# Norm factors from logarithm and exponential on ScalarE, with the table loads called ahead, and a first k tile handed over by itself

## The diff under test

In `root`, ScalarE now takes Ln of sum plus epsilon into `MS`, waits for it, and takes Exp of minus half of that straight into the factor (`RN`, `RM` or `RH`). VectorE's reciprocal goes; its Newton step stays. Three operations on one column (`table_of`) are added on ScalarE, which call for Gelu ahead of the wait for `z`, for Sigmoid after the gelus, and for Ln after the gates `SG1`; each also waits for itself. In `residual`, the first pair of k tiles is made one tile at a time, with a signal each, so that the signal `raw` counts five steps and not four, and `rows` waits accordingly. `stay_warm` ahead of `fi` 0 goes from 22 to 16 matmuls.

```diff
--- before.py
+++ after.py
@@ -313,6 +313,7 @@
         bn, ag, lnr, lnm = column("bn", 6), column("ag", 2), column("lnr", 1), column("lnm", 1)
         dsk, eye16 = column("dsk", PAIRS), column("eye16", C)
         msq, rstd = column("msq", 2), column("rstd", 1)
+        spare = column("spare", 1)
         cnt = at("cnt", [P, KW, POOL_MAX], 123.75)
         RN = at("RN", [P, NKEY], 122.5)
         MS = at("MS", [P, NKEY], 190)
@@ -565,11 +566,13 @@
                 for i in range(n):
                     mm(psum(key)[:, 0:N1], panel(PANEL[key])[:, i % KD, :], x[:, i % KD, :], start=True, stop=True)
 
-            def rows(t, a=0, b=N1, ready=None, each=1):
+            def rows(t, a=0, b=N1, ready=None, each=1, split=False):
 
                 def tile(k):
-                    if ready is not None and k % each == 0:
-                        pe.wait_ge(ready, k // each + 1)
+                    if ready is not None and split and k < 2:
+                        pe.wait_ge(ready, k + 1)
+                    elif ready is not None and k % each == 0:
+                        pe.wait_ge(ready, k // each + 1 + int(split))
                     return t[:, k, a:b]
                 return tile
 
@@ -787,9 +790,9 @@
                 sums_follow("n1", i, N1, NORM["mix"]["sq"])
             sums_follow("n1", 4, N1, NORM["mix"]["sq"])
 
-            stay_warm(("fi", 0), 22, MG)
+            stay_warm(("fi", 0), 16, MG)
             for i in range(16):
-                wide(("fi", i), PANEL["fi", i], 0, KD, N1, rows(xh1, ready=NORM["pre1"]["raw"], each=2))
+                wide(("fi", i), PANEL["fi", i], 0, KD, N1, rows(xh1, ready=NORM["pre1"]["raw"], each=2, split=True))
                 if i == 1:
                     mean_square(("n2", 0), SQ, N1, NORM["pre1"]["sq"], (4, 4))
             for i in range(4):
@@ -810,7 +813,7 @@
 
             stay_warm(("cx", 0), 14, HID)
             for i in range(2):
-                wide(("cx", i), PANEL["cx", i], 0, KD, N1, rows(xg2, ready=NORM["pre2"]["raw"], each=2))
+                wide(("cx", i), PANEL["cx", i], 0, KD, N1, rows(xg2, ready=NORM["pre2"]["raw"], each=2, split=True))
             mean_square(("n4", 0), SQ, N1, NORM["pre2"]["sq"], (4, 4))
             for i in range(2):
                 wide(("bx", i), PANEL["bx", i], 0, KD, N1, rows(xg2))
@@ -889,10 +892,15 @@
                 ins.then_inc(achain, 1)
                 act.wait_ge(achain, chain[0])
 
-            def root(n_key, name, n):
+            def root(n_key, name, n, dst):
 
                 filled(act, (n_key, 0))
-                A(MS[:, 0:n], psum((n_key, 0))[:, 0:n], ACT.Sqrt, bias=eps).then_inc(NORM[name]["rt"], 1)
+                after(A(MS[:, 0:n], psum((n_key, 0))[:, 0:n], ACT.Ln, bias=eps))
+                A(dst[:, 0:n], MS[:, 0:n], ACT.Exp, scale=-0.5).then_inc(NORM[name]["rt"], 1)
+
+            def table_of(func):
+
+                after(A(spare, eps, func))
 
             act.dma_start(lam[:, 0:3, :].rearrange("p n a -> p (n a)"), io["ssm"][:, 0:3 * PAIRS]).then_inc(lam_in, 16)
 
@@ -958,7 +966,7 @@
                     A(SQN[:], XN[:], ACT.Square, scale=1.0 / 32).then_inc(xn_sq, 1)
                 u_out(t - 4)
                 x_high(t)
-            root("n0", "win", NKEY)
+            root("n0", "win", NKEY, RN)
             for t in range(TAU - 4, TAU):
                 u_out(t)
 
@@ -1055,6 +1063,7 @@
                 else:
                     after(ins)
             gate(7)
+            table_of(ACT.Gelu_apprx_tanh)
             filled(act, ("z", 0))
             for b in range(2):
                 src = psum(("z", 0), 2)[:, W4 * b:W4 * b + 2 * N1].rearrange("p (f t h) -> p f t h", f=2, t=TAU)
@@ -1064,6 +1073,7 @@
                         ins.then_inc(evicted[BANK["z", 0]], 1)
                     else:
                         ins.then_inc(z_ready, 1)
+            table_of(ACT.Sigmoid)
             for i in range(2):
                 filled(act, ("gl", i))
                 A(SG1[:, 2 * i:2 * i + 2, :], tiles(("gl", i), N1), ACT.Sigmoid).then_inc(evicted[BANK["gl", i]], 1)
@@ -1087,9 +1097,10 @@
                 for h in range(2):
                     act.wait_ge(NORM[before]["x"], h + 1)
                     A(SQ[:, 4 * h:4 * h + 4, :], x[:, 4 * h:4 * h + 4, :], ACT.Square, scale=1.0 / 32).then_inc(NORM[name]["sq"], 1)
+            table_of(ACT.Ln)
             for i in range(4):
                 post("wo", i, "mix", "mix_post")
-            root("n1", "mix", N1)
+            root("n1", "mix", N1, RM)
             pre("pre1", "mix", x1)
             for i in range(16):
                 filled(act, ("fi", i))
@@ -1097,12 +1108,12 @@
                     act.wait_ge(hid_ready, i - 1)
                 A(R[i % 2][:], tiles(("fi", i), N1), ACT.Relu).then_inc(evicted[BANK["fi", i]], 1)
                 if i == 1:
-                    root("n2", "pre1", N1)
+                    root("n2", "pre1", N1, RH)
             for i in range(4):
                 post("fo", i, "mlp", "mlp_post")
-            root("n3", "mlp", N1)
+            root("n3", "mlp", N1, RM)
             pre("pre2", "mlp", x2)
-            root("n4", "pre2", N1)
+            root("n4", "pre2", N1, RH)
 
             def evict(key, dst, func, n):
                 filled(act, key)
@@ -1169,7 +1180,6 @@
                 filled(dve, (n_key, 0))
                 t, r = MS[:, 0:n], dst[:, 0:n]
                 dve.wait_ge(NORM[name]["rt"], 1)
-                link(nc.vector.reciprocal(r, t))
                 STT(t, psum((n_key, 0))[:, 0:n], RMS_EPS, r, ALU.add, ALU.mult).then_inc(evicted[BANK[n_key, 0]], 1)
                 freed(dve, (n_key, 0))
                 link(STT(t, t, -0.5, r, ALU.mult, ALU.mult))
@@ -1397,9 +1407,9 @@
                 dve.wait_ge(NORM[name]["og"], 8)
                 dve.wait_ge(NORM[following]["gain"], 2)
                 for i in range(4):
-                    sl = slice(2 * i, 2 * i + 2)
-                    link(TT(Og[:, sl, :], Og[:, sl, :], over_k(RM[:], 2, N1), ALU.mult))
-                    TT(xg[:, sl, :], xg[:, sl, :], Og[:, sl, :], ALU.add).then_inc(NORM[following]["raw"], 1)
+                    for sl in ((slice(0, 1), slice(1, 2)) if i == 0 else (slice(2 * i, 2 * i + 2),)):
+                        link(TT(Og[:, sl, :], Og[:, sl, :], over_k(RM[:], sl.stop - sl.start, N1), ALU.mult))
+                        TT(xg[:, sl, :], xg[:, sl, :], Og[:, sl, :], ALU.add).then_inc(NORM[following]["raw"], 1)
                 dve.wait_ge(NORM[name]["o"], 4)
                 for h in range(2):
                     sl = slice(4 * h, 4 * h + 4)
```

## The computation

```python
def rmsnorm(x, g):
    xf = x.astype(jnp.float32)
    y = xf * lax.rsqrt(jnp.mean(xf * xf, axis=-1, keepdims=True) + RMS_EPS)
    return (y * g.astype(jnp.float32)).astype(x.dtype)
...
        h = rmsnorm(x, norm_mix_pre[l])
        proj = h @ w_in[l]
...
        x = x + rmsnorm(merged @ w_out[l], norm_mix_post[l])
        h = rmsnorm(x, norm_mlp_pre[l])
        f = jnp.square(jax.nn.relu(h @ w_ff_in[l])) @ w_ff_out[l]
        x = x + rmsnorm(f, norm_mlp_post[l])
```

## Where the time went without the edit

| | |
|---|---|
| runs | 496.22, 497.24 and 499.97 us; median 497.24 us |
| profiled execution | 496.7 us, its span on the slowest core 494.5 us |
| spans of the 8 cores | 490.7 to 494.5 us, mean granted clock 0.988 to 0.996 |
| busy on the slowest core | TensorE 467.9 us (95%), VectorE 207.9, ScalarE 135.3, GpSimd 121.3 |

### Profiler output for the unedited kernel

How to read it: one execution, slowest core, us unless ns; L and a number is a source line. 1 busy time by engine, 2 the same in 40 slices (tenths; PEclk the granted TensorE clock), 3 DMA queues, 4 the chain that set the end, 5 groups by cost and what they waited for, 6 DMA issues and landing times.

```text
span 494.5 us, 9932 instructions; the slowest of 8 cores (490.7 to 494.5 us)
## 1 busy us (share of the span) xinstructions
PE 467.9 (95%) x3698; PEld 442.2 (89%) x3698; DVE 207.9 (42%) x310; ACT 135.3 (27%) x265; POOL 121.3 (25%) x174
## 2 busy tenths in 40 slices
PE   1899999997999999999999999998999999999995
PEld 0678898996899899899999999997969999999994
DVE  4856998989994120632222000006354210000384
ACT  4745221885372303210110011102021013010322
POOL 2558998879970100010000000000000000000000
PEclk9999999999999899999999999999999999999999
DMA  7986148204389897257789977773687989898821
GB/s 217 284 267 207 37 129 299 85 2 171 107 77 335 250 311 259 87 185 280 275 232 327 348 260 260 276 258 133 210 299 266 331 293 311 262 357 285 312 99 44
DMA packets 24705, 111.62 MB, mean 226 GB/s; under 512 B 6507, under 2 KB 10452, under 8 KB 12500
## 3 DMA queue, kind: packets, MB, share of 16 engines
q1 hardware_dynamic: 23932, 110.34, 67.3%
q10 hardware_dynamic: 728, 0.65, 0.7%
HBM read 108.65 MB, written 1.15 MB: 222 GB/s over the span
## 4 chain that ended last, share of the span: by engine, by line
PE 79%; DVE 13%; issue 3%; DMA 2%; ACT 1%; DVEq 0%; SPq 0%; POOLq 0%; ACTq 0%
PE acc L558 46%; PE acc L803 13%; PE acc L616 3%; PE acc L622 3%; PE acc L619 3%; DMA raw<-in_panels 2%; PE acc L583 2%; PE acc L689 1%; PE acc L823 1%; DVE W L1330 1%; DVE tr L1329 1%; DVE W L1326 1%; PE acc L654 1%; DVE tr L1325 1%; PE acc L760 1%
## 5 line engine op out<-in xcount | busy, mean ns | idle before, releaser
L558 PEld LDWEIGHTS acc<-xh,raw 128*128 128x128 f32 x1280 | 149.7, 191 | 2.3 <-issue 2.3
L558 PE MATMUL acc<-xh,raw 128*128 128x128 f32 (+1 forms) x1280 | 150.7, 280 | 0.9 <-DVE xh L1402 0.9
L803 PE MATMUL acc<-HID,raw 128*128 128x144 f32 x512 | 63.2, 286 | 0.0
L803 PEld LDWEIGHTS acc<-HID,raw 128*128 128x128 f32 x512 | 62.9, 190 | 0.0
L558 PE MATMUL acc<-XN,raw 128*128 128x144 f32 x320 | 41.4, 290 | 0.5 <-DVE V L412 0.5
L558 PEld LDWEIGHTS acc<-XN,raw 128*128 128x128 f32 x320 | 40.3, 193 | 1.4 <-issue 1.3
L1172 DVE RECIPROCAL RM<-MS 128x144 f32<-128x144 f32 x2 | 2.1, 1053 | 82.6 <-ACT MS L895 82.6
L616 PE MATMUL acc<-WUH,XPH 128*128 128x512 f32 x64 | 19.7, 428 | 11.0 <-ACT WUH L921 11.0
L1533 POOL TENSOR_TENSOR rstd<-rstd,half_neg 128x1 f32<-128x1 f32 x1 | 0.6, 564 | 119.9 <-DVE rstd L1515 119.9
L1533 POOL TENSOR_TENSOR lnr<-lnr,half_neg 128x1 f32<-128x1 f32 x1 | 0.6, 577 | 106.8 <-DVE lnr L1442 106.8
L616 PEld LDWEIGHTS acc<-WUH,XPH 128*128 128x128 f32 x64 | 12.4, 199 | 14.8 <-issue 12.6
(11 more groups left out here) (336 smaller groups left out, 741.9 us busy)
## 6 DMA issues: line engine op xcount, KB each, us to landing
raw<-in_panels SPq DMA_DIRECT2D x94, 1024.0 KB, 6.1
xp<-in_x_strided SPq DMA_DIRECT2D x8, 512.0 KB, 11.7
XN<-in_x_window SPq DMA_DIRECT2D x1, 1088.0 KB, 9.6
raw<-in_panels SPq DMA_DIRECT2D x2, 512.0 KB, 8.5
b_scr<-brow ACTq DMA_DIRECT2D x1, 612.0 KB
xres<-in_x_window SPq DMA_DIRECT2D x1, 576.0 KB, 5.1
wst<-in_w_s SPq DMA_DIRECT2D x1, 512.0 KB, 9.8
fin<-in_final_row SPq DMA_DIRECT2D x1, 512.0 KB, 8.9
```

The lines of the kernel that those rows point to most:

```text
L558: last = mm(tiles(key, n)[:, j, :], panel(p)[:, at_ + j * kb + k, :], x(k), start=(k == 0), stop=(k == kb - 1))
L803: last = mm(tiles(("fo", i), N1)[:, j, :], panel(p)[:, k, :], HID[:, BLOCKS * h + k, :], start=(h == 0 and k == 0), stop=(h == 1 and k == ...
```

## On the chip

The kernel now needs 0.61% less time.

The changed kernel takes 495.11 us (median of 12 runs) against 498.78 us for the kernel before (12 runs beside it). Four of the 12 runs of each kernel were over 4% slower than its fastest; without them the medians are 494.3 and 497.3 us and the ratio is 0.9939, with a 95% interval of 0.9912 to 0.9965: some 3.0 us faster (1.7 to 4.4), within the 1% that I had called the same. I had predicted 494.9 us, 2.3 us less. That 494.9 lies beside 495.11 is chance; what compares is 2.3 us with 3.0.

A forecast was written before the change was run, and what follows sets the result against it. TensorE holds 79% of the chain that ended last, so edits elsewhere pay only where it waits: 1.86 us at the first norm plus 0.44 at the second, 2.30 together, 497.24 - 2.3 = 494.9 us, range 492.6 to 497.2.

The forecast's parts named there:

- The load on the path: First norm, after the output product: fetching Ln's table early takes the root's table load off the path, gain 1.42 us.
- Reciprocal out, Exp in: At each of the two norms: 0.89 us in place of 1.64 from root to Newton, gain 0.75 us (0.66 to 0.86).
- The split costs: At each of the two norms: making the first pair in two steps costs 0.31 us (0.2 to 0.4).
- Warm matmuls: First norm: sixteen instead of 22 gain nothing by themselves; with 22 TensorE would lose some 0.2 us.
- One set for Ln and Exp: At each root: one table set holds both Ln and Exp, so no load stands between them.
- the slower rival: At the roots: Ln and Exp in different sets, reloads make it 1.54 us slower, 498.8 us; chance 0.03.
- The clock and Exp's latency: At the norms: a lower TensorE clock or 0.75 us extra Exp latency per norm, 496.4 to 496.7 us; chance 0.12.
- Gelu and sigmoid hidden: At the gate: gelu's early load saves nothing; the sigmoid's gives 0 to 0.4 us, taken as 0.
- the first rival: More loads on the path, at the gate and where GpSimd works beside VectorE: 0.4 to 1.3 us more gain; chance 0.13.
- the term for the gate: At the multiply after the second sigmoid: 0 to 0.4 us if its delay is owed to the first, taken as 0.
- Input norm and softmax hidden: Input norm and softmax: the reciprocal and the Exp load go, but TensorE or VectorE is busy meanwhile, so nothing is gained.
- A sign against me: Ahead of the norms: the prediction is wrong if the time before 190 us shrinks by more than 0.5 us.

## Review

### Why the prediction was right, and where it was not

- *The load on the path*: right. 1.42 us by the rows, 1.42 when put back; not the 2.66 us that the page "ScalarE: Activation LUTs" of the Trainium skill (section "What ACT_TABLE_LOAD costs") gives for a switch; its 1.28 us for the load agrees.
- *Reciprocal out, Exp in*: right, 0.75 predicted and 0.74 measured; Exp took 0.32 us where I had taken 0.30 from rows of 0.19 and 0.39.
- *The split costs*: right in sign, 0.31 predicted and 0.34 measured. So 1.42 + 0.74 - 0.34 = 1.82 us where the stretch lost 1.83, and 0.40 at the second norm both ways.
- *Warm matmuls*: that 16 gain nothing held; that 22 would lose 0.2 us did not (0.00). I took the end of the run of matmuls, 5.55 us behind its start, for the start of the next, which comes after 5.39.
- *One set for Ln and Exp*: no load stands inside a root, so the slower rival is out. The Trainium skill says on the page "ScalarE: Activation LUTs" (section "Table sets: the hidden batching unit") that one set holds both, and the trace agrees.
- *The clock and Exp's latency*: neither came; 1.00 through both norms, 0.90 us from Ln to Newton.
- *Gelu and sigmoid hidden*: right on cores where GpSimd is not beside the gate; where it draws out the first multiply, the sigmoid's table in time saves 0.6 to 0.8 us, the condition of the first rival, and where it draws out the second, nothing. But the term for the gate, 0 of "0 to 0.4", was mis-sized by 0.35 us. I had asked whether the multiply's delay was owed to the sigmoid ahead of it; it was owed to its place in VectorE's program, which the input norm moved. (The first rival's 492.6 us does not follow from its terms: 0.4 to 1.3 us off 494.9 are 494.5 to 493.6.)
- *Input norm and softmax hidden*: the softmax's load is gone, as foreseen, but the step failed by 0.31 us. I looked at whether TensorE waits for `XN`, and it does not; but VectorE runs on into work that ends last 70 us later, and an earlier VectorE met GpSimd otherwise. That the loss arises on VectorE, in operations of the softmax that take longer, is shown; that the meeting with GpSimd is the cause is not, and stays open.
- *A sign against me*: I had named a time before 190 us that shrinks by more than 0.5 us. On the slowest cores the last squares come 0.67 us earlier (197.34 and 196.67), but 0.55 of that lies ahead of the first projection, where cores of one execution differ by more.

The gate and the stretch ahead of the scan cancel within 0.04 us, so the total owes its nearness to luck as well: 2.27 us in the traces for 2.30.

### What to carry to other kernels

Price each part at the stretch where a wait ends last, and undo each alone: here one part of a gaining change (the split) cost 0.34 us at each of two norms. When a consumer waits for pieces of its input, order its loops so that little is left to do behind the last piece; that was worth 1.33 us at each of two norms, beside 1.42 us for the one table load on the path. And where an edit moves a distant stage by some 0.3 us, count the instructions ahead of that stage on its engine before looking for a cause beside it.

### What the runs showed of the hardware

In these traces an engine's program has fixed places at which the next instruction starts late, be it a multiply or a wait whose semaphore is long up. VectorE paused at record 315 (0.40 us from the end of the record before, in place of 0.05) and, where nothing hid it, at 443 (0.41 in the kernel before) and 571 (0.42 without the split); ScalarE at 58 (0.41), 315 (0.32) and 443 (0.31); GpSimd at 64 (0.44) and 192 (0.37). 315, 443 and 571, and 64 and 192, lie 128 apart; ScalarE's 58 is off that spacing by one. Behind an operation of some 0.35 us or longer, or in a wait, the pause does not show (VectorE's 571 in the kernel before: 0.04 behind 0.35 us). The Trainium skill, in "Runtime: NRT & Kernel Launch" (section "Instruction fetch mechanics"), says that an engine fetches its program in blocks of 256 instructions and that crossing a block's end is mostly hidden. Fixed places fit blocks, though these lie 128 records of the trace apart; that the pause is such a fetch no run here shows, and at the gate the pause was not hidden, 0.35 us.
